# Decoder trunk on eight cores: the first x loaded in pieces ahead of the rest, a second buffer for squares, and refitted places of the steps

### What is the reference?

```python
def rms_norm(x, g):
    xf = x.astype(jnp.float32)
    y = xf * lax.rsqrt(jnp.mean(xf * xf, axis=-1, keepdims=True) + RMS_EPS)
    return (y * g.astype(jnp.float32)).astype(x.dtype)
...
def reference(x, pre_mix_g, w_in, ..., w_out, post_mix_g, pre_mlp_g, mlp_w1, mlp_w2, post_mlp_g):
    splits = [CONF_COLS, CONF_COLS + SC_COLS, CONF_COLS + SC_COLS + ATT_COLS]
    for l in range(DEPTH):
        h = rms_norm(x, pre_mix_g[l])
        u = h @ w_in[l]
        u_conf, u_sc, u_att, u_lru = jnp.split(u, splits, axis=-1)
        y_a = conformer_conv_mixer(u_conf, ...)   # GLU, causal depthwise conv of 31 taps, group norm, swish
        y_b = short_conv_mixer(u_sc, ...)         # B * conv3(C * x)
        y_c = moba_attention(u_att)               # causal, own block of 256 and the top 3 past blocks
        y_d = rglru_mixer(u_lru, ...)             # conv4, gated linear recurrence (a scan), times GELU gate
        y = jnp.concatenate([y_a, y_b, y_c, y_d], axis=-1) @ w_out[l]
        x = x + rms_norm(y, post_mix_g[l])
        h = rms_norm(x, pre_mlp_g[l])
        m = jnp.square(jax.nn.relu(h @ mlp_w1[l])) @ mlp_w2[l]
        x = x + rms_norm(m, post_mlp_g[l])
    return x
```

### What does the change do?

Five things. (1) x of chunk 0 comes in four pieces, two from each of two queues, as the first transfers; GpSimd's first weight and the constants on SyncE's queue wait until all four are there; x of chunks 1 and 2 are issued by ScalarE at the `exp` steps of stages 0 and 1; the small work on the parameters moves behind the first norm. (2) The second half's squares of the MLP norm (and of the very first norm) are kept in four tiles of `YT`, not in `sq4`, so they no longer wait for the first half's matmul; later writers of `YT` wait for the norm's second matmul. (3) A projection waits for each normalised tile by itself, not for the eighth before its first matmul. (4) The places in `AT`, `ALONE` and `SCORES` change. (5) `AHEAD` goes from 9 to 11: `y` steps 9 and 10 stand between those of `wo`, not behind them. `scalar_relu` gives False for every n, since all `EXTRA` are 0; and `AT` holds some new names that no step uses.

```diff
--- before.py
+++ after.py
@@ -74,41 +74,51 @@
 
 
 AT = {
-    ("v", 0): -24.91, ("v", 1): -24.29, ("v", 2): -22.45, "yev7": -20.04, "pr24": -19.19, ("px24", 0): -14.82,
...
-    "nr": 28.67, ("nh", 0): 29.9, ("cout", 1): 32.52, ("nh", 1): 34.12, ("nh", 2): 35.71, ("nh", 3): 36.4,
-    "qconst": 36.59, ("nh", 4): 36.87, ("nh", 5): 37.23, ("nh", 6): 37.79, ("nh", 7): 37.99, ("px8", 0): 49.31,
-    "wst3": 50.1, ("px8", 1): 50.92, "pr8": 51.57, ("px8", 2): 52.72, ("padd", 0): 52.91, "wst7": 53.33,
-    ("px8", 3): 56.37, ("psq", 0): 57.8, ("pst", 0): 61.09, ("padd", 1): 62.24, "yst3": 62.91, ("ph", 0): 62.92,
-    ("ph", 1): 65.07, ("psq", 1): 65.17, ("pst", 1): 66.24, "pnr": 67.84, ("ph", 2): 68.71, ("ph", 3): 69.48,
+    ("v", 0): -25.48, ("v", 1): -24.29, ("v", 2): -23.91, ("v", 3): -22.45, "yev7": -19.44, "pr24": -19.19,
...
+    "nr": 28.67, ("cout", 1): 33.06, ("nh", 0): 34.11, ("nh", 1): 35.21, ("nh", 2): 35.35, ("nh", 3): 35.46,
+    ("nh", 4): 35.63, ("nh", 5): 36.19, ("nh", 6): 36.39, ("nh", 7): 37.8, "qconst": 41.61, ("px8", 0): 49.31,
+    "wst3": 50.06, ("px8", 1): 50.92, "wst7": 51.03, "pr8": 51.57, ("px8", 2): 52.82, ("padd", 0): 53.52,
+    ("px8", 3): 54.07, ("psq", 0): 55.5, ("pst", 0): 60.66, ("padd", 1): 61.71, ("ph", 0): 62.92, "yst3": 62.92,
+    ("ph", 1): 65.07, ("psq", 1): 65.17, ("pst", 1): 66.24, "pnr": 67.41, ("ph", 2): 68.71, ("ph", 3): 69.48,
     ("ph", 4): 69.58, ("ph", 5): 71.69, ("ph", 6): 81.47, ("ph", 7): 88.75}
 ALONE = {
-    ("v", 0): -25.47, ("v", 1): -24.83, ("xstore", 0): -24.32, ("k", 0): -22.48, ("v", 2): -19.09, "yst7": -11.82,
-    ("xstore", 1): -8.72, ("px24", 2): -8.65, "gate": -8.6, ("xstore", 2): -6.46, ("px24", 3): -5.48, ("k", 1): -5.43,
...
+    ("v", 0): -25.47, ("v", 1): -24.83, ("xstore", 0): -24.32, ("k", 0): -22.48, ("v", 2): -22.45, ("v", 3): -19.09,
...
     ("nsq", 1): 23.74, ("nadd", 1): 23.94, ("swish", 1, 0): 25.44, ("nst", 0): 26.33, ("cout", 1): 31.14,
-    ("nh", 0): 31.34, ("nst", 1): 31.42, ("nh", 1): 32.45, ("nh", 2): 32.59, ("nh", 3): 33.88, ("nh", 4): 34.61,
-    ("nh", 5): 34.64, ("nh", 6): 35.48, ("nh", 7): 37.77, "wst3": 48.97, ("px8", 1): 51.56, ("px8", 2): 51.61,
-    ("px8", 3): 51.7, "wst7": 55.27, "yst3": 55.29, ("psq", 0): 56.89, ("psq", 1): 63.4, ("ph", 1): 66.47,
-    ("ph", 3): 69.15, ("ph", 4): 71.41, ("ph", 5): 73.91, ("pst", 1): 76.29}
-SCORES = [(2.15, 28.31, 2), (0.63, 26.9, 3), (0.1, 31.01, 3), (-0.51, 30.99, 3)]
-AHEAD = 9
+    ("nh", 0): 31.34, ("nst", 1): 31.42, ("nh", 1): 32.45, ("nh", 2): 32.59, ("nh", 3): 33.17, ("nh", 4): 33.88,
+    ("nh", 5): 34.64, ("nh", 6): 35.48, ("nh", 7): 37.77, "wst3": 49.39, ("px8", 1): 51.56, ("px8", 2): 51.61,
+    ("px8", 3): 51.7, "wst7": 55.27, "yst3": 55.29, ("psq", 0): 56.9, ("padd", 0): 60, ("psq", 1): 62.85,
+    ("padd", 1): 64, ("pst", 0): 78, "pnr": 78.6, ("ph", 0): 78.7, ("ph", 1): 78.8, ("ph", 2): 78.9, ("ph", 3): 79.0,
+    ("ph", 4): 79.1, ("ph", 5): 79.2, ("ph", 6): 79.3, ("ph", 7): 79.4, ("pst", 1): 86.14}
+SCORES = [(1.55, 28.5, 2), (-0.92, 28.87, 3), (0.1, 29.62, 4), (-0.51, 30.99, 3)]
+AHEAD = 11
+EXTRA = {
+    ("relu", 0): 0.0, ("relu", 1): 0.0, ("relu", 2): 0.0, ("relu", 3): 0.0}
 STAGE = 100.0
 SW = 28 + T
+
+
+def scalar_relu(m, n):
+
+    share = max(0, min(32, round(EXTRA["relu", (m + 1) % 4])))
+    return n * share // 32 != (n + 1) * share // 32
 
 
 def stage_order(NL):
@@ -154,8 +164,8 @@
                     step(("ri", c, k), "ri", i, c, k)
                 for k in range(2):
                     step(("swish", c, k), "swish", i, c, k)
-            step("gelu", "table", "gelu_apprx_tanh_and_others")
-            step("exp", "table", "natural_log_exp_and_others")
+            step("gelu", "table", "gelu_apprx_tanh_and_others", 2 * i)
+            step("exp", "table", "natural_log_exp_and_others", 2 * i + 1)
             if t >= 2:
                 step("gate", "gate", i)
                 step("sel", "sel", i)
@@ -297,6 +307,7 @@
         d_kc = [sig("d_kc%d" % h) for h in range(4)]
         d_qc = [sig("d_qc%d" % h) for h in range(4)]
         d_xl = [sig("d_xl%d" % b) for b in range(3)]
+        d_xf = [sig("d_xf%d" % c) for c in range(4)]
         d_xs = [sig("d_xs%d" % b) for b in range(3)]
         d_wb = [sig("d_wb%d" % j) for j in range(NWB)]
         d_st = [sig("d_st%d" % c) for c in range(2)]
@@ -307,7 +318,7 @@
 
         a_lruc, a_sq, a_kv, a_q, a_sel = sig("a_lruc"), sig("a_sq"), sig("a_kv"), sig("a_q"), sig("a_sel")
         a_rg, a_glu, a_bcx, a_exp, a_gn, a_lru = sig("a_rg"), sig("a_glu"), sig("a_bcx"), sig("a_exp"), sig("a_gn"), sig("a_lru")
-        a_wo, a_y, a_r, a_att = sig("a_wo"), sig("a_y"), sig("a_r"), sig("a_att")
+        a_wo, a_y, a_r, a_att, a_hid = sig("a_wo"), sig("a_y"), sig("a_r"), sig("a_att"), sig("a_hid")
 
         v_par, v_ks, v_x, v_h, v_gate = sig("v_par"), sig("v_ks"), sig("v_x"), sig("v_h"), sig("v_gate")
         v_pad, v_glu, v_cx, v_dg, v_sc, v_gn = sig("v_pad"), sig("v_glu"), sig("v_cx"), sig("v_dg"), sig("v_sc"), sig("v_gn")
@@ -355,14 +366,37 @@
         def n_rows(h):
             return slice(0, 64) if h % 2 == 0 else slice(64, 128)
 
+        def squares(i, gb, g):
+
+            return YT[:, 0:4, :] if g and (gb or i == 0) else sq4[:]
+
+        def after_squares(e, i):
+
+            if i:
+                e.wait_ge(*p_stat.at(("n", i - 1, 16, 1)))
+
         def added(w, dc):
 
             return (pt[0:2], pt[2:4])[dc // 4] if w == "w" else sq1
 
         order = stage_order(NL)
+
+        def first_quarter(e, c):
+
+            e.dma_start(out=xb[0][:, 2 * c:2 * c + 2, :].rearrange("p c t -> p (c t)"), in_=x_d[0][:, 2 * c * T:(2 * c + 2) * T]).then_inc(*d_xf[c].up("in", 16))
+
+        def x_there(e, i):
+
+            if i:
+                e.wait_ge(*d_xl[i % 3].at(i))
+            else:
+                for c in range(4):
+                    e.wait_ge(*d_xf[c].at("in"))
 
         def sync_program(e):
             sp = Engine(e)
+            for half in range(2):
+                first_quarter(e, 2 * half)
 
             def shifted(i, c):
 
@@ -381,6 +415,7 @@
                         e.dma_start(out=strip[32 * k:32 * k + 32, g, :], in_=gc[32 * g:32 * g + 32, c, 4 - k:4 - k + SW]).then_inc(*d_st[c].up(i, 16))
 
             e.dma_start(out=par[:], in_=par_d).then_inc(*d_par.up("in", 16))
+            x_there(sp, 0)
             e.dma_start(out=cb[:], in_=cb_d).then_inc(*d_cb.up("in", 16))
             e.dma_start(out=avg32[:], in_=avg_d).then_inc(*d_avg.up("in", 16))
             for h in range(4):
@@ -416,6 +451,8 @@
                         pool.wait_ge(*p_bd.at(("x", i - 1, 1)))
                         pool.wait_ge(*d_bd.at(l - 1))
                     e.dma_start(out=bdb[:].rearrange("p a b -> p (a b)"), in_=bd_d[l]).then_inc(*d_bd.up(l, 16))
+                if what == "in" and i == 0 and j == 14:
+                    x_there(pool, 0)
                 slot, before = wslot.take(key, (enders[by], event))
                 wait_for(pool, before)
                 w_d = {"in": win_d, "out": wout_d, "w1": w1_d, "w2": w2_d}[what]
@@ -433,9 +470,11 @@
                 bank, before = ring.take(key, reader)
                 wt = weight(wkey).rearrange("p (a b) -> p a b", a=8)
                 wait_for(pe, before)
-                pe.wait_ge(*v_h.at((key[0], 16, 7) if done is p_hid else (key[1], 0, 7)))
+                normed = (key[0], 16) if done is p_hid else (key[1], 0)
                 for kc in range(7):
+                    pe.wait_ge(*v_h.at(normed + (kc,)))
                     e.matmul(psb[bank][:], lhsT=wt[:, kc, :], rhs=h[:, kc, :], start=(kc == 0), stop=False)
+                pe.wait_ge(*v_h.at(normed + (7,)))
                 e.matmul(psb[bank][:], lhsT=wt[:, 7, :], rhs=h[:, 7, :], start=False, stop=True).then_inc(*done.up(key))
 
             for stage in order:
@@ -449,7 +488,7 @@
                         wait_for(pe, before)
                     pe.wait_ge(*v_sq.at(key + (g,)))
                     bank = (st_r if gb else mm_r).of(key)
-                    e.matmul(psb[bank][:], lhsT=onesb[:], rhs=sq4[:, 0, :], start=(g == 0), stop=(g == 1)).then_inc(*p_stat.up(key + (g,)))
+                    e.matmul(psb[bank][:], lhsT=onesb[:], rhs=squares(i, gb, g)[:, 0, :], start=(g == 0), stop=(g == 1)).then_inc(*p_stat.up(key + (g,)))
                 elif kind in ("wst", "yst"):
                     i, dc = a
                     key = (kind[0], i)
@@ -468,11 +507,11 @@
                     key = ("v", i, ts)
                     bank, before = proj_r.take(key, (a_kv, key))
                     wait_for(pe, before)
-                    pe.wait_ge(*v_h.at((i, 0, 7)))
                     for j in range(2):
                         wt = weight(("in", i, 14 + j)).rearrange("p (a b) -> p a b", a=4)
                         for k4 in range(4):
                             kc = 4 * j + k4
+                            pe.wait_ge(*v_h.at((i, 0, kc)))
```

(113 more changed lines are left out.)

### Where does the old version spend its time?

One profiled execution on the slowest core, in us unless ns is written; L12 is line 12 of the kernel. 1 busy time (PEld: TensorE's weight loads), 2 busy tenths in 40 slices (PEclk: granted clock), 3 DMA queues, 4 the chain that ended last, 5 costly groups with the idle time before them and its releaser, 6 DMA issues.

```text
span 3211.0 us, 50814 instructions; the slowest of 8 cores (3204.2 to 3211.0 us)
## 1 busy us (share of the span) xinstructions
PE 3054.7 (95%) x15200; PEld 1394.3 (43%) x15200; DVE 1776.3 (55%) x3339; ACT 1489.8 (46%) x2547; POOL 781.7 (24%) x1484
## 2 busy tenths in 40 slices
PE   5699999999999999999999999999999999999987
PEld 2244444444444444444444444444444444444433
DVE  2555564655647365563755657455483655645462
ACT  3653454644435354463534536356353535546311
POOL 2022222122222222212222221222222222221221
PEclk9699999999999999999999999999999999999999
DMA  9299989989999998979999998997999999897896
GB/s 213 41 137 132 171 137 145 167 126 177 154 161 160 144 183 127 167 126 143 194 136 174 149 159 151 141 174 120 165 164 145 186 134 168 139 148 132 129 149 116
DMA packets 260389, 480.25 MB, mean 150 GB/s; under 512 B 34848, under 2 KB 56224, under 8 KB 259744
## 3 DMA queue, kind: packets, MB, share of 16 engines
q0 software_dynamic: 212544, 386.49, 81.5%
q10 hardware_dynamic: 17136, 67.12, 7.0%
q1 hardware_dynamic: 30448, 23.39, 2.9%
HBM read 812.02 MB, written 33.55 MB: 263 GB/s over the span
## 4 chain that ended last, share of the span: by engine, by line
PE 83%; ACT 5%; issue 5%; DVE 4%; DMA 2%; SPq 1%; DVEq 0%; ACTq 0%; POOL 0%; POOLq 0%
PE ps L438 32%; PE ps L625 26%; PE ps L614 7%; PE ps L439 4%; PE ps L538 3%; PE ps L556 3%; PE ps L476 2%; PE ps L566 2%; PE ps L582 1%; DVE sb_hid L1028 1%; PE ps L599 1%; ACT sb_pt L751 1%; DMA sb_R<-sb_gc 1%; DMA sb_wb<-w_in 1%; SPq L381 1%
## 5 line engine op out<-in xcount | busy, mean ns | idle before, releaser
L422 POOL DMA_DIRECT2D sb_wb<-w x1024 | 540.4, 528 | 1736.0 <-PE ps L439 1239.5
L625 PE MATMUL ps<-sb_hid,sb_wb 128*128 128x512 bf16 x4096 | 906.3, 379 | 23.9 <-ACT sb_sq L865 23.5
L438 PE MATMUL ps<-sb_hB,sb_wb 128*128 128x512 bf16 x3584 | 858.4, 379 | 34.1 <-DVE sb_hid L1030 26.3
L625 PEld LDWEIGHTS ps<-sb_hid,sb_wb 128*128 128x128 bf16 x4096 | 398.8, 98 | 508.6 <-issue 31.8
L438 PEld LDWEIGHTS ps<-sb_hB,sb_wb 128*128 128x128 bf16 x3584 | 341.5, 98 | 463.2 <-issue 89.3
L438 PE MATMUL ps<-sb_hA,sb_wb 128*128 128x512 bf16 x2016 | 483.6, 380 | 4.9 <-DMA sb_wb<-w_in 3.4
L1028 DVE TENSOR_SCALAR sb_hid<-ps 128x512 bf16<-128x512 f32 x512 | 351.8, 687 | 213.9 <-PE ps L439 212.3
L751 ACT ACTIVATE sb_pt<-ps 128x512 bf16<-128x512 f32 (+3 forms) x640 | 318.0, 531 | 297.5 <-PE ps L538 229.7
L1030 DVE TENSOR_TENSOR sb_hid<-sb_hid,ps 128x512 bf16<-128x512 bf16 x512 | 352.2, 688 | 55.1 <-DVE sb_hid L1028 2.3
L855 ACT COPY sb_R<-ps 128x512 f32<-128x512 f32 x256 | 150.2, 587 | 497.3 <-PE ps L625 352.9
L438 PEld LDWEIGHTS ps<-sb_hA,sb_wb 128*128 128x128 bf16 x2016 | 194.5, 98 | 243.2 <-issue 19.8
(11 more groups left out here) (114 smaller groups left out, 2706.2 us busy)
## 6 DMA issues: line engine op xcount, KB each, us to landing
sb_wb<-w POOLq DMA_DIRECT2D x1024, 256.0 KB, 5.6
sb_wb<-w_in POOLq DMA_DIRECT2D x320, 256.0 KB, 5.8
sb_wb<-w_out POOLq DMA_DIRECT2D x128, 256.0 KB, 5.3
xs<-sb_x ACTq DMA_DIRECT2D x48, 512.0 KB, 9.9
sb_x<-xs ACTq DMA_DIRECT2D x48, 512.0 KB, 10.4
sb_R<-sb_gc SPq DMA_DIRECT2D x512, 33.8 KB, 5.5
out<-sb_x ACTq DMA_DIRECT2D x16, 512.0 KB, 8.7
sb_x<-x ACTq DMA_DIRECT2D x3, 2048.0 KB, 19.4
```

The source lines that it names most:

```text
L422: e.dma_start(out=wb[slot][:], in_=w_d[l, j]).then_inc(*d_wb[slot].up(key, 16))
L438: e.matmul(psb[bank][:], lhsT=wt[:, kc, :], rhs=h[:, kc, :], start=(kc == 0), stop=False)
L625: q = e.matmul(psb[bank][:], lhsT=wt[:, k, :], rhs=hid[:, 8 * qt + k, :], start=(qt + k == 0), stop=(qt == 3 and k == 7))
```

### What were the times without the change?

| | |
|---|---|
| median of 3 runs | 3218.61 us (3218.13 to 3338.7) |
| the profiled execution, its own time | 3212.57 us |
| its span on the slowest core | 3211.0 us (cores 3204.2 to 3211.0) |
| granted TensorE clock, mean per core | 0.988 to 0.99 |
| TensorE (PE) busy | 3054.7 us, 95% |
| VectorE (DVE), ScalarE (ACT), GpSimd (POOL) busy | 55%, 46%, 24% |
| chain that ended last | PE 83%, ACT 5%, issue 5%, DVE 4%, DMA 2% |
| DMA share of 16 engines, weights' queue alone | 81.5% |

### What happened to the run time?

New time over old: 0.991, so faster.

The changed kernel takes 3190.08 us (median of 14 runs) against 3219.43 us of the kernel before beside it: a ratio of 0.991, 95% interval 0.9895 to 0.9925. That is 29 us less, 0.9%. The profiled execution took 3187.01 us, with spans of 3169.5 to 3185.5 us on its eight cores, where the one before had 3204.2 to 3211.0 us: the fastest core gained 35 us, the slowest only 25.5.

The account below looks back on a forecast made before the run. TensorE was taken to bound the kernel, busy 3054.7 of 3211.0 us, so only idle time could be won: 13 + 5 + 17 + 7 + 3 = 45 us off 3218.6, less a few for new waits, about 3177 us, range 3160 to 3199.

Parts of the forecast that it names:

- the 5 us kept back for new waits: Steady stages: TensorE's waits for the evacuated y bank total 22.0 us, of which the prediction counted 17 us as saved.
- The start: Chunk 0's loading: with 4 MB less in front, first full projection near 21 us instead of 34.5, 13 us saved.
- The first x alone: Start: only chunk 0's x loads ahead of the weights, without the other two x (4 MB, some 15 us).
- Stage 0's norm: Stage 0: TensorE idles 13.12 us for the MLP norm's squares; all four value projections go first, 5 us saved.
- The squared ReLU: Steady stages: waits of 24.6 us over 32 times; VectorE's normalised tiles leave that phase, squares and scan stay, 7 us saved.
- the way to the other side: New waits of 2 to 3 us at `wst7` and scores in 15 stages, and late weights; ends near 3235 us.
- The end: End of the kernel: the last MLP norm gets its tile-wise start, 3 us saved.
- The likeliest case: Whole kernel: 45 us off 3218.6, less a few for new waits, about 3177 us; within 2% given 0.88.
- the y bank: Steady stages: with `wst7` earlier, four y steps (6.9 us) instead of two (3.5 us) cover the evacuation, 17 us saved.
- all other places, steady stages: Steady stages: the forecast's only term here was 7 us saved on waits for the squared ReLU.

### Why was the prediction right, and which terms of it missed?

The forecast was 45 us less with 42 put into the number (3177 us), the measured gain is 29 us (3190.08 against 3219.43 us, ratio 0.991, interval 0.9895 to 0.9925), or 31 us by the medians that the differences below are taken from (3187.01 against 3218.37 us).

**The main cause.** One number of the place table makes nearly all of the net gain: the last statistics matmul of the output projection (`wst7`) moved from the third y step behind the first statistics matmul to behind the first. Its chain (Ln and Exp, the post-norm's products, the evacuation of a y bank) then has four y steps, 6.9 us, of other matmuls to hide behind instead of two, 3.5 us, and TensorE's waits of 1.57 us, one in each of 14 stages and one more in the last, vanish. With that number alone changed in the old kernel the time was 3190.49 us, 28 us less, ratio 0.9921 (0.99 to 0.9942). With it alone put back in the new one the time was 3210.18 us, 23 us more than the changed kernel. The prediction named this mechanism and counted 17 us for it; it was worth 22.8 us on core 3 from chunk 1's end to chunk 15's (old kernel against the old one with that number alone), and 2.4 us more from there to the end, so the 5 us kept back for new waits in this chain were not needed.

**The start was over-valued.** The forecast put the first full projection at 21 us and called 13 us won, passed on in full to the end of chunk 0. The projection started at 24.5 to 27.8 us, and of the gain only 4.5 us reached the end of chunk 0 (132.2 to 127.7 us on the mean of the eight cores). Two steps failed:

- "The first x alone" was to come much sooner. It was complete at 11.58 us on core 7, against 12.27 on core 1 before with 4 MB more queued behind it on the same queue (10.8 to 12.3 us against 12.3 to 13.7 over all cores): the x behind it held the first one up by little or nothing. This agrees with the Trainium skill, "DMA: Bandwidth & Descriptors", section "Queues, rings and completion order", by which each DMA engine takes the descriptors of one ring in order. It is no clean comparison, as the one x now comes in four pieces on two queues and without weights beside it. What did come late beside the three x were the weights, which come on another queue: with the three x together again, TensorE waited 5.04 us for a weight of the value projections and 4.02 us for the next. Now the weights' issue waits for x, to 12.12 us instead of 3.50, so some of what the missing 4 MB freed was given away. How much, no run tells.
- The rest of the change loses part of it in stage 0. With the loading of x alone undone, chunk 0 ended 8.3 us later (mean of eight cores), so the start is worth that; but what arrived was 4.5. The rest went to waits such as that of the second short convolution, 1.22 us before and 4.33 after; this is read from the traces, no run took that wait away.

**Stage 0's norm** was forecast at 5 us and gave 3.7 on core 3: the wait for the squares fell from 13.12 to 7.59 us, by the 5.58 us of the four value projections that moved into it. These had taken 5.9 us behind the wait before, part of it at a low clock. That cost now falls on the next projection, whose seven matmuls took 3.15 us, where they take 1.67 us at the full clock (granted clock 0.50 from 145 to 149 us), and a new wait of 0.55 us stands ahead of it. The buffer for the second half's squares, taken out alone, cost 2.5 us here and nothing in later stages.

**The squared ReLU** was forecast at 7 us net, and the sum had no other term for the rest of the new places. Its waits fell by more (24.6 to 13.5 us), but the same re-ordering opened a wait of the same size: 10.5 us in 8 places for the block selection, since one pair of projections and not two stands between the gate's matmuls and the transposes. Moving the transposes behind the last projections only moved the wait (9.6 us at the first scores). So on core 3, the fastest, the other places gave 1.8 us in the steady stages, over those of `wst7` alone (2699.1 against 2700.9 us), and on the mean of the eight cores they lost 1 us (2704.5 against 2703.6 us).

**What the sum left out: the first 31-tap convolution.** It moved ahead by two hidden steps and ran deeper into the transfers that fill its strip, the buffer of shifted copies of its input. The kernel before waited for them too, 2.2 to 6.6 us in all on a core from 200 to 3000 us, the longest 2.3 us; now it was 3.6 to 12.0 us, the longest 4.1 us. After one of 3.74 us the granted clock fell (0.53 over the next 3.60 us), and the convolution's 32 matmuls took 3.60 instead of 1.91 us. With that one place put back these waits were on no core, the old ones neither; chunk 1 to 15 took 8.6 us less on the mean and up to 15.6 us less (core 7), the spread of the cores fell from 16.0 to 7.2 us, and the kernel took 3174.0 us, 13 us less, ratio 0.9857 (0.984 to 0.9874). The forecast had named new waits as the way to the other side, but looked for them at the statistics matmul, the scores and the weights; they came at the selection and at the strip.

**The end** was forecast at 3 us for the tile-wise start of the last MLP norm, and this gave nothing. Chunk 15 to the end is 2.3 us shorter on core 3, but with the place of `wst7` alone it was already 2.4 us shorter. Seven of the eight matmuls of the first hidden step start by tile, and then TensorE waits 8.44 us for the eighth tile, whose place on VectorE is far behind the rest; before, all eight waited 7.5 us.

The terms, as the mean of the eight cores in the profiled executions, whose span fell from 3208.2 to 3176.8 us (two y steps, 3.45 us, moved across the bounds of the second and last):

| term | forecast, us | measured, us |
|---|---|---|
| the start, to the end of chunk 0 | 13 | 4.5 |
| stage 0's norm | 5 | 3.8 |
| the y bank (`wst7` alone), steady stages and end | 17 | 24.5 |
| all other places, steady stages | 7 | -1.0 |
| tile-wise start at the end | 3 | -0.2 |
| sum (of the unrounded terms) | 45 | 31.5 |

The likeliest case was about 13 us too low in time. That the number came so near is in part luck: the largest term was real and too low by 7.5 us, which made up for nearly half of the 16.5 us that the start and the other places were over-valued by.

### What carries over to other kernels?

When many steps are placed anew, count for each wait what work stands between its release and its use, before and after: here one matmul moved two steps forward did nearly all that the refit did net, and two waits that the refit opened or lengthened (10.5 us at the selection; at the strip 4 to 12 us, where it had been 2 to 7) ate the rest. A step that hangs on many small transfers needs slack, since its lateness differs from core to core and the metric takes the worst. Here the loads queued behind the first one of their queue cost that one little (12.27 against 11.58 us); what came late beside them was the stream on the other queue.
